# Routed experts: the extra blocks in three rounded passes like the others, gate and up weights rounded by ScalarE, down weights split by GpSimd

**Profiler page.** The page is one execution under the profiler, slowest core; times in us unless marked ns, Lnnn a source line. Parts: engine busy times, 40 slices in busy tenths (PEclk is TensorE's granted clock), DMA queues, the critical chain, the costliest instruction groups (busy, mean ns, idle before and its releaser), DMA issues. The chain is left out here.

```text
span 2792.1 us, 32533 instructions
## 1 busy us (share of the span) xinstructions
PE 2645.9 (95%) x12682; PEld 2169.2 (78%) x12682; DVE 1614.3 (58%) x2314; ACT 744.3 (27%) x1355; POOL 819.9 (29%) x816
## 2 busy tenths in 40 slices
PE   6999999999999999999999999999999898879994
PEld 4888887877778888888888799888888677666663
DVE  4343468988746545655455556543434666657766
ACT  2100126676511001110011245421011245432332
POOL 1111121222321111221111278521111311036775
PEclk9999999999999999999999999999999999979997
DMA  3333333333235434344344400033333362138995
GB/s 103 96 98 99 98 93 104 104 100 98 79 106 151 140 118 143 113 142 147 111 143 121 141 1 1 16 96 94 97 98 98 66 82 43 33 143 288 332 338 193
DMA packets 456267, 325.80 MB, mean 117 GB/s; under 512 B 34369, under 2 KB 420754, under 8 KB 455858
## 3 DMA queue, kind: packets, MB, share of 16 engines
q1 hardware_dynamic: 433992, 282.77, 34.9%
q10 hardware_dynamic: 15498, 32.54, 3.7%
q0 software_dynamic: 6624, 8.41, 0.9%
HBM read 323.06 MB, written 16.32 MB: 122 GB/s over the span
## 5 line engine op out<-in xcount | busy, mean ns | idle before, releaser
L253 PE MATMUL bank<-h_hi,w_hi 128*128 128x512 f32 x1992 | 792.8, 398 | 29.9 <-DVE h_lo L325 11.3
L231 POOL TENSOR_SCALAR w_hi<-w_lo_exact 128x1024 fp32r<-128x1024 f32 x325 | 360.0, 1108 | 1510.6 <-DMA w_lo_exact<-in_ffn_w_gate 403.9
L255 PE MATMUL bank<-h_hi,w_lo 128*128 128x512 f32 x1992 | 778.6, 391 | 0.0
L254 PE MATMUL bank<-h_lo,w_hi 128*128 128x512 f32 x1992 | 778.5, 391 | 0.0
L245 DVE TENSOR_TENSOR w_lo<-w_lo_exact,w_hi 128x1024 fp32r<-128x1024 f32 x369 | 456.1, 1237 | 150.7 <-POOL w_hi L231 134.0
L253 PEld LDWEIGHTS bank<-h_hi,w_hi 128*128 128x128 f32 x1992 | 375.8, 189 | 118.6 <-issue 23.9
L254 PEld LDWEIGHTS bank<-h_lo,w_hi 128*128 128x128 f32 x1992 | 376.1, 189 | 79.5 <-issue 3.4
L255 PEld LDWEIGHTS bank<-h_hi,w_lo 128*128 128x128 f32 x1992 | 375.7, 189 | 79.6
L253 PE MATMUL bank<-g_hi,w_hi 128*128 128x512 f32 x704 | 273.9, 389 | 0.0
L254 PE MATMUL bank<-g_lo,w_hi 128*128 128x512 f32 x704 | 273.9, 389 | 0.0
L255 PE MATMUL bank<-g_hi,w_lo 128*128 128x512 f32 x704 | 273.9, 389 | 0.0
(11 more groups left out here) (482 smaller groups left out, 3805.3 us busy)
## 6 DMA issues: line engine op xcount, KB each, us to landing
w_lo_exact<-in_ffn_w_gate SPq DMA_DIRECT2D x88, 512.0 KB, 3.8
w_lo_exact<-in_ffn_w_up SPq DMA_DIRECT2D x88, 512.0 KB, 3.9
w_lo_exact<-in_ssm_w_in SPq DMA_DIRECT2D x48, 512.0 KB, 4.1
mod_w<-in_w_mod ACTq DMA_DIRECT2D x48, 512.0 KB, 3.8
e_lo_exact<-in_w_gate SPq DMA_DIRECT2D x46, 512.0 KB, 8.8
e_lo_exact<-in_w_up SPq DMA_DIRECT2D x46, 512.0 KB, 9.5
e_lo_exact<-in_w_down SPq DMA_DIRECT2D x46, 512.0 KB, 5.8
w_lo_exact<-in_ffn_w_down SPq DMA_DIRECT2D x32, 512.0 KB, 4.0
```

The costliest lines, as they stand in the source:

```text
L231: ge.tensor_scalar(k.w_hi[:, u % SLOTS, :], k.raw[:, u % SLOTS, :], 1.0, 0.0, ALU.mult, ALU.add).then_inc(*k.up("w hi", u))
L253: te.matmul(k.bank[bank][:, :], hi, x_hi, start=first, stop=False)
L254: te.matmul(k.bank[bank][:, :], hi, x_lo, start=False, stop=False)
L255: return te.matmul(k.bank[bank][:, :], lo, x_hi, start=False, stop=stop)
```

**Timings so far.**

| | us |
|---|---|
| median of 3 launches | 2799.05 (2793.59 to 2800.66) |
| the profiled launch's own time | 2793.32 |
| its span | 2792.1 |
| TensorE busy, matmuls | 2645.9 (95% of the span) |
| VectorE busy | 1614.3 (58%) |
| GpSimd busy | 819.9 (29%) |
| ScalarE busy | 744.3 (27%) |

**Task.**

```
def hierarchical_moe(h, ...):
    # every token picks one of 4 groups, and in it 2 of 4 experts
    combine = jnp.sum(jax.nn.one_hot(expert_idx, N_EXPERTS, dtype=F32) * weights[..., None], axis=-2)
    y = jnp.zeros_like(h)
    for e in range(N_EXPERTS):                       # 16 experts
        hidden = jax.nn.silu(h @ w_gate[e]) * (h @ w_up[e])     # 1024 -> 256
        y = y + combine[..., e:e + 1] * (hidden @ w_down[e])    # 256 -> 1024
    return y
...
x = x + gate_f[:, None, :] * hierarchical_moe(...)
return rms_norm_2(x, norm_final)
```

**Patch.** All 23 blocks are now computed in three rounded passes, so the exact branches in TensorE's, ScalarE's and VectorE's code go. The rounding of units 0 to 3 (gate and up) moves from GpSimd to ScalarE, in a new function. VectorE makes the `lo` part of units 0 to 3 of every block, and of no down unit. GpSimd rounds units 4 and 5 and makes their `lo` part too.

```diff
 def moe_split_pool(k, b, i):
-    if b in EXTRAS_AT:
+    if i < 4:
         return
     ge, n = k.ge, TURN[b, i]
     ge.wait_ge(*k.at(f"expert load {n % RING}", (b, i)))
     ge.tensor_scalar(k.e_hi[...], k.e_raw[...], 1.0, 0.0, ALU.mult, ALU.add).then_inc(*k.up("expert hi", (b, i)))
+    ge.wait_ge(*k.at("expert hi", (b, i)))
+    ge.tensor_tensor(k.e_lo[...], k.e_raw[...], k.e_hi[...].bitcast(F32), ALU.subtract).then_inc(*k.up("expert lo by pool", (b, i)))
+
+def moe_split_scalar(k, b, i):
+    ae, n = k.ae, TURN[b, i]
+    ae.wait_ge(*k.at(f"expert load {n % RING}", (b, i)))
+    ae.activation(k.e_hi[:, n % RING, :], k.e_raw[:, n % RING, :], ACT.Copy).then_inc(*k.up("expert hi by scalar", (b, i)))
 
 def moe_split_vector(k, b, i):
-    if b in EXTRAS_AT:
-        return
     ve, n = k.ve, TURN[b, i]
-    ve.wait_ge(*k.at("expert hi", (b, i)))
+    ve.wait_ge(*k.at("expert hi by scalar", (b, i)))
     ve.tensor_tensor(k.e_lo[...], k.e_raw[...], k.e_hi[...].bitcast(F32), ALU.subtract).then_inc(*k.up("expert lo", (b, i)))
...
 def unit_ready(k, b, i):
-    return k.at(f"expert load {TURN[b, i] % RING}", (b, i)) if b in EXTRAS_AT else k.at("expert lo", (b, i))
+    return k.at("expert lo" if i < 4 else "expert lo by pool", (b, i))
...
 def moe_gate_up_tensor(k, b):
-        if b in EXTRAS_AT:
-            ins = te.matmul(out, k.xt_exact[:, m, :], w_exact, start=m == 0, stop=m == KD - 1)
-        else:
-            te.matmul(out, k.xt_hi[:, m, :], w_hi, start=m == 0, stop=False)
-            ...
+        te.matmul(out, k.xt_hi[:, m, :], w_hi, start=m == 0, stop=False)
+        te.matmul(out, k.xt_lo[:, m, :], w_hi, start=False, stop=False)
+        ins = te.matmul(out, k.xt_hi[:, m, :], w_lo, start=False, stop=m == KD - 1)
...
 def moe_scalar(k):
+    for i in range(4):
+        moe_split_scalar(k, 0, i)
     moe_rows_hi_scalar(k, 0)
     for b in range(BLOCKS):
+        if b + 1 < BLOCKS:
+            for i in range(4):
+                moe_split_scalar(k, b + 1, i)
         ae.wait_ge(*k.at("gate up", (b, 1)))
...
 def moe_vector(k):
         if b + 1 < BLOCKS:
             moe_rows_lo_vector(k, b + 1)
-        moe_split_vector(k, b, 4)
-        if b not in EXTRAS_AT:
-            ve.wait_ge(*k.at("hidden hi", b))
-            ve.tensor_tensor(k.ht_lo[...], ...).then_inc(*k.up("hidden lo", b))
-        moe_split_vector(k, b, 5)
+        ve.wait_ge(*k.at("hidden hi", b))
+        ve.tensor_tensor(k.ht_lo[...], ...).then_inc(*k.up("hidden lo", b))
```

More of the change, by code:

```diff
@@ L68 @@
                       ("expert tensor", ("h turned", "ranked", "listed", "x turned", "gate row", "rows turned", "gate up", "hidden turned", "expert down")),
-                      ("expert scalar", ("h natural", "x natural", "expert act", "rows hi", "hidden hi", "expert out", "gate natural", "combined a", "y square",
+                      ("expert hi", ("expert lo by pool",)),
+                      ("expert scalar", ("expert hi by scalar", "h natural", "x natural", "expert act", "rows hi", "hidden hi", "expert out", "gate natural", "combined a", "y square",
                                          "y log", "y rms")),
@@ L2745, in moe_gate_up_tensor @@
         te.wait_ge(*k.at("expert prod", b - 2))
-    te.wait_ge(*rows_ready(k, b, 1))
+    te.wait_ge(*k.at("rows lo", (b, 1)))
     for m in range(KD):
@@ L2751, in moe_gate_up_tensor @@
             te.wait_ge(*unit_ready(k, b, m // 4 * 2 + 1))
-        w_hi, w_lo, w_exact = (t[:, n:n + 2, m % 4 * D_EXPERT:(m % 4 + 1) * D_EXPERT] for t in (k.e_hi, k.e_lo, k.e_raw))
-        if b in EXTRAS_AT:
-            ins = te.matmul(out, k.xt_exact[:, m, :], w_exact, start=m == 0, stop=m == KD - 1)
-        else:
-            te.matmul(out, k.xt_hi[:, m, :], w_hi, start=m == 0, stop=False)
-            te.matmul(out, k.xt_lo[:, m, :], w_hi, start=False, stop=False)
-            ins = te.matmul(out, k.xt_hi[:, m, :], w_lo, start=False, stop=m == KD - 1)
+        w_hi, w_lo = (t[:, n:n + 2, m % 4 * D_EXPERT:(m % 4 + 1) * D_EXPERT] for t in (k.e_hi, k.e_lo))
+        te.matmul(out, k.xt_hi[:, m, :], w_hi, start=m == 0, stop=False)
+        te.matmul(out, k.xt_lo[:, m, :], w_hi, start=False, stop=False)
+        ins = te.matmul(out, k.xt_hi[:, m, :], w_lo, start=False, stop=m == KD - 1)
         if m % 4 == 3:
@@ L2764, in moe_down_tensor @@
     te = k.te
-    te.wait_ge(*hidden_ready(k, b))
+    te.wait_ge(*k.at("hidden lo", b))
     for half in range(2):
@@ L2773, in moe_down_tensor @@
                 te.wait_ge(*unit_ready(k, b, 4 + m))
[L2774 to L2780, removed]
+            hi, lo = k.ht_hi[:, b % 2, span(m)], k.ht_lo[:, b % 2, span(m)]
+            te.matmul(out, hi, k.e_hi[:, n, cols], start=m == 0, stop=False)
+            te.matmul(out, lo, k.e_hi[:, n, cols], start=False, stop=False)
+            ins = te.matmul(out, hi, k.e_lo[:, n, cols], start=False, stop=m == 1)
             if half or m:
@@ L2848, in moe_tensor @@
         if b:
-            te.wait_ge(*hidden_ready(k, b - 1))
+            te.wait_ge(*k.at("hidden lo", b - 1))
         for m in range(2):
```

19 lines of the change are left out of this document (6 added, 13 removed).

**Estimate beforehand.** GpSimd was to replace TensorE as the bound at 12.6 us a block; the later loop end, 45.6 us, plus 1 for low-clock matmuls gave 46.6, taken as 47 on a median of 2799.05: 2846 us, range 2815 to 2876.

**After the run.** The kernel now needs 1.2% more time.

The changed kernel takes 2827.42 us (median of 4 launches, 2823.89 to 2828.4), the kernel before 2797.22 on the same chip (4 launches, 2793.59 to 2800.66). The ratio is 1.0116, with a 95% interval of 1.0101 to 1.0131: slower by 30 us. The profiled launch's own time is 2826.93 and its span 2825.7, against 2793.32 and 2792.1.

A forecast was written before the change was run, and what follows sets the result against it.

The forecast's parts named there:

- main case: Expert loop: GpSimd replaces TensorE as bound at 12.6 us a block; 2846 us, own range 2833 to 2862, chance 82%.
- rarer turns: Rival in the expert loop: one or two meetings a block, GpSimd needing 10.15 to 11.1 us; 2800 to 2820, chance 7%.
- What is removed from TensorE: Expert loop: with pure three-pass blocks and TensorE still the bound, 22 steps of 9.32 us make 205.0, a gain of 22.8.
- GpSimd's list, 9.20 us unhindered: GpSimd's work per block: two roundings 2.10, two subtractions 4.68, two indirect transfers with gaps 2.42 us.
- 3.6 meetings, 12.6 us a block: GpSimd in the loop: 3.6 of VectorE's four subtractions per block delay it, making a block 12.6 us.
- The price of one meeting, 0.95: Each VectorE `e_lo` that meets a GpSimd data instruction adds 0.95 us to GpSimd, as the two take turns.
- The row of 1.85 us: Old kernel's profile: an indirect transfer took 1.85 us against 1.04, read as waiting for VectorE's `e_lo`.
- Ahead of the loop, +3.7: Before block 0: ScalarE's roundings move the first matmul 4.7 us later, 1 taken back for less GpSimd work; net 3.7.
- GpSimd's last `e_lo`: End of the loop: after 271.4 us of GpSimd blocks from 2527.1, the last down unit's `lo` is ready at 2798.5.
- TensorE's longest wait for GpSimd's `e_lo`: Sign in the profile: TensorE's longest wait should be for GpSimd's `e_lo` at the down matmuls.
- GpSimd's `e_lo` at 3.3 us, VectorE's above 2: Signs in the profile: mean `e_lo` about 3.3 us on GpSimd, 2.34 at its shortest, and above 2 on VectorE.
- TensorE's low clock: Rival in the loop: idling drops TensorE to 1.2 GHz and makes it the bound; 2888 at 14.5 a block, chance 6%.

The follow-up runs named there:

- Experiment 1: Changed kernel, but VectorE subtracts for the down units too and GpSimd only rounds them; 2789.46 us against 2795.79 for the kernel before, ratio 0.9968.
- experiment 5: Changed kernel, but ScalarE rounds all six units, VectorE subtracts for all six, GpSimd keeps only two transfers; 2788.9 us against 2794.36 before, ratio 0.9979.
- experiment 3: Changed kernel with three `yo` buffers instead of two, ScalarE waiting for the scattering of b-3; 2844.87 us against 2795.79 for the kernel before, ratio 1.0174.
- Experiment 9: All rounding on ScalarE (first ten units on GpSimd), all subtracting on VectorE, one down unit handled earlier; 2775.19 us against 2796.18 before, ratio 0.993.
- experiment 2: Changed kernel, VectorE filling gate and up `e_lo` by a one-input scaled copy, subtraction left out; 2800.72 us against 2795.79 before, ratio 1.0017.

**Why the prediction was right, and where its terms were off.**

The forecast was 2846 us, in a range of 2815 to 2876, and slower with 0.92; the result is 2827.42. It lies inside the stated range, but below the main case's own 2833 to 2862 and above the 2800 to 2820 of the rarer turns: the number of meetings was overestimated, and the width of the range took it in. The direction and the mechanism stand: GpSimd becomes the bound of a block, at over 11 us, because it got two subtractions that take 2.4 us each and has to take turns with VectorE. Experiment 1 shows that it is these subtractions, experiment 5 that the turns go away with GpSimd's data work, and experiment 3 shows the forecast's own pattern.

- **What is removed from TensorE**, 22 steps of 9.32: right. Experiment 9 runs at 9.38.
- **GpSimd's list, 9.20 us unhindered**: nearly right. The rounding takes 1.07 (1.05), the subtraction 2.40 (2.34), so the subtraction into the rounded form takes 0.06 more than the addition; the gap ahead of the gathering is 0.30 (0.17). Taking the two meetings off 11.37, it comes to 9.6.
- **The step that failed: 3.6 meetings, 12.6 us a block.** Measured are two in the commonest block, at 0.80 and 0.93, and 2.3 in the mean; a block takes 11.38 and 11.46 by `e_act` in the two profiles, 11.6 by the scatterings of the first. I had argued from how rare the gaps in VectorE's run are, as if its run fell anywhere in GpSimd's list. But the two engines are tied by the scattering, its landing, `yo` with two buffers and `ht_hi`, and in ten of 18 blocks come back to one phase, in which VectorE's run lies beside the transfers, two `e_lo` passing free. Untied, by a third buffer, the same instructions meet 3.6 times and a block takes 12.8 by the scatterings, 12.0 by `e_act`: the forecast's own number of meetings and nearly its 12.6, and the time, 2844.87, is within 2 us of the forecast. That it is this tie that holds the phase rests on the one run and on the chain of rows read above. Why the tied kernel leaves its phase in eight blocks is read above in one of them, where the scattering lands sooner; for the others it stays open.
- **The price of one meeting, 0.95**: about right as what a data instruction pays (2.03 for 1.06 and 3.21 for 2.41 in experiment 3). For a transfer it is the rest of the `e_lo` that is running when it starts (0.84 for the one of 2578.94).
- The row of 1.85 us was read rightly: the transfers are stretched, 1.84 and 1.96 in the median against 1.0, and without that the block of 11.37 would take 9.6. The rule weighed there does not give the time of these transfers: the Trainium skill, "SBUF — State Buffer", "Who interferes with whom", infers that tensor_tensor on VectorE leaves descriptor generation alone. Each of these transfers also reads its list of rows (`choice_i`, `list_i`) from SBUF, and no run here tells whether that reading or the descriptors are what waits. The same section's statement that a VectorE instruction with two SBUF inputs contends with GpSimd's reads agrees with experiment 5, 1.21 without such reads.
- **Ahead of the loop, +3.7**: 4.7 by the first `e_act`. 2.1 are a later first matmul (37.0 after the router's scores, 34.9 before), less than forecast; 2.6 are matmuls at the low clock: the first gate and up take 8.35 us (2522.80 to 2531.15) and took 5.80 (2513.98 to 2519.78), and the granted clock there is 0.66 in the window below, where it was 1.00; the first 12 matmuls stand 0.43 apart, at 1.2 GHz, after the 6.69 us for which TensorE had nothing to do, and the others 0.23. For the clock I had allowed 1 us at the end of the sum. The window of the changed kernel (columns of the earlier trace rows):

```profile
2522.80:2531.10 8.30, 8.30 (x26) 6.62 (x27) 4.49 (x4) 1.61 (x2) 0.00 (x0) 0.66 0.20 61
```

- **GpSimd's last `e_lo`** ends at 2784.35 and was forecast for 2798.5; its 22 blocks from the loop's first rounding take 249.2 us, not 271.4. This one term is 22 us too large, and the forecast was 19 too high; it begins 1.3 later behind the router's scores than forecast, and what follows it takes 1.1 more than the 1 allowed. The 6.6 us by which the profiled launch starts the stage late hide some of the miss in that row: without it the event lies at 2777.7.
- **TensorE's longest wait for GpSimd's `e_lo`**: wrong in the changed kernel, 0.9 us once; it waits for `xt_lo` and `hid`, which come late behind VectorE's run. The wait that I named is in experiment 3, 28.0 us in 14.
- **GpSimd's `e_lo` at 3.3 us, VectorE's above 2**: wrong, for the same reason; the medians are 2.40 and 1.21. Nor are all blocks alike, with `e_act` every 12 to 13 us: the steps run from 8.2 to 14.9. I had written that a GpSimd `e_lo` near 2.34 would refute the forecast. It refutes the number of meetings; GpSimd is the bound all the same, busy 47 of 50 us.
- **The rivals.** Of "rarer turns", given 7%, the number of meetings nearly came true, 2.3 for one or two, but not its 11.1 a block: two meetings take 11.37, since the list itself is longer by 0.4, and some blocks have three or four. TensorE's low clock is seen (0.94 to 0.97 granted in the windows, 0.87 in experiment 3) and is not the bound.

**What to carry to other kernels.**

Before work goes to GpSimd, count its whole list for one period, indirect transfers and their gaps included, and add VectorE's instructions on two SBUF inputs that run beside it; a list of 9.6 us became 11.4, and an idle share of the old kernel says little, since it was idle time that hid the turns. If ScalarE can take the rounding, as here with 1.05 us for 128x1024, leave GpSimd its transfers only: that, with ScalarE's and VectorE's pieces put where TensorE needs them first, made the same three-pass form 0.7% faster instead of 1.2% slower. Two engines that take turns have a phase, so a buffer more can cost time: count meetings in the trace after the change, over many blocks and not in one, and don't take them from the load of either engine.

**What the runs showed of the hardware.**

- An indirect transfer of GpSimd that starts during a VectorE subtraction waits for its end and then takes its plain 1.0 us: it ended 1.00 and 0.98 us after that moment in the changed kernel (2580.78, 2583.03) and 0.97 in experiment 9 (2603.98). An `e_lo` that starts once the transfer has stopped waiting neither delays it nor is delayed (1.21 in the changed kernel, 1.22 in experiment 9).
- A scattering lands at no fixed time after GpSimd's part of it: 5.9 us in one row of the changed kernel, 4.0 in another (2580.78 to 2586.65, 2603.49 to 2607.50).
- Beside a VectorE instruction with one SBUF input, 0.70 us for 128x1024 to the rounded form, transfers were still stretched (experiment 2): the scattering took 1.30 us in the median against 0.97 at the shortest.
- At 376 GB/s (experiment 9, 2680 to 2720) the DMA engines were busy all the time (1.00), and TensorE still had no gap.
